# Interleaving the narrow matmuls with the wide ones in the gate/up units of an attention and FFN layer

**Profile.** One profiled execution on the slowest core, in us unless ns is written; L12 is line 12 of the kernel. 1 busy time (PEld: TensorE's weight loads), 2 busy tenths in 40 slices (PEclk: granted clock), 3 DMA queues, 4 the chain that ended last, 5 costly groups with the idle time before them and its releaser, 6 DMA issues.

```text
span 1710.9 us, 26075 instructions
## 1 busy us (share of the span) xinstructions
PE 1694.6 (99%) x9509; PEld 1481.8 (87%) x9509; DVE 1294.0 (76%) x1428; ACT 834.1 (49%) x1042; POOL 206.5 (12%) x325
## 2 busy tenths in 40 slices
PE   9999999999999999999999999999999999999997
PEld 7899999888888888888888888888887888888886
DVE  5877667537877777777777777777789978878886
ACT  6454454433444454544554545554455544444454
POOL 1010112001011111111111111111101000000043
PEclk9999999999999999999999999999999999999999
DMA  8745656832267777777777777677788876867854
GB/s 230 170 99 148 164 133 178 290 98 74 75 167 204 197 183 183 186 185 194 184 177 181 200 199 192 178 184 191 189 242 238 261 225 206 246 180 191 257 155 142
DMA packets 311346, 315.52 MB, mean 184 GB/s; under 512 B 10224, under 2 KB 259328, under 8 KB 305136
## 3 DMA queue, kind: packets, MB, share of 16 engines
q1 hardware_dynamic: 289856, 226.81, 43.3%
q0 software_dynamic: 18864, 81.27, 24.3%
q10 hardware_dynamic: 2560, 6.53, 1.1%
HBM read 205.83 MB, written 30.41 MB: 138 GB/s over the span
## 4 chain that ended last, share of the span: by engine, by line
PE 74%; DVE 1%; issue 0%; ACT 0%; DVEq 0%; POOLq 0%; POOL 0%; ACTq 0%
PE ps L2719 31%; PE ps L2770 23%; PE ps L2725 16%; PE ps L2703 2%; PE ps L2708 1%; PE ps L2685 1%; DVE split L2226 0%; PE ps L2689 0%; DVE down_slot L2235 0%; ACT split L1545 0%; DVE tmp L1718 0%; DVE split L1693 0%; PE ps L2414 0%; DVE xres L2251 0%; DVE operand_lo L2240 0%
## 5 line engine op out<-in xcount | busy, mean ns | idle before, releaser
L1445 ACT ACTIVATE split<-raw 128x1024 fp32r<-128x1024 f32 x295 | 312.1, 1058 | 342.4 <-DVE raw L2096 112.9
L2085 DVE TENSOR_TENSOR split<-raw,split 128x1024 fp32r<-128x1024 f32 x295 | 360.5, 1223 | 139.1 <-ACT split L1445 134.9
L2770 PE MATMUL ps<-split,operand_hi 128*128 128x512 f32 x1232 | 380.7, 390 | 1.0 <-DVE operand_lo L2240 0.8
L2770 PEld LDWEIGHTS ps<-split,operand_hi 128*128 128x128 f32 x1232 | 231.3, 188 | 51.0 <-DVE operand_lo L2240 1.2
L2719 PE MATMUL ps<-hT,split 128*128 128x512 f32 x984 | 246.4, 392 | 0.0
L2770 PE MATMUL ps<-split,operand_lo 128*128 128x512 f32 x616 | 239.8, 389 | 0.0
L1545 ACT ACTIVATE split<-down_slot 128x2048 fp32r<-128x2048 f32 (+1 forms) x84 | 148.6, 1774 | 177.5 <-PE ps L2770 87.6
L2719 PEld LDWEIGHTS ps<-hT,split 128*128 128x128 f32 x984 | 177.0, 189 | 31.7
L2226 DVE TENSOR_TENSOR split<-down_slot,split 128x2048 fp32r<-128x2048 f32 (+1 forms) x84 | 177.2, 2109 | 20.9 <-ACT split L1545 17.4
L2719 PE MATMUL ps<-oT,split 128*128 128x512 f32 x656 | 164.3, 392 | 0.0
L2725 PEld LDWEIGHTS ps<-hT,split 128*128 128x128 f32 x984 | 134.2, 190 | 9.6
(11 more groups left out here) (236 smaller groups left out, 2431.0 us busy)
## 6 DMA issues: line engine op xcount, KB each, us to landing
raw<-in_ffn_w_gate_up_dram SPq DMA_DIRECT2D x172, 512.0 KB, 4.8
raw<-raw POOLq DMA_DIRECT2D x99, 512.0 KB, 4.5
down_slot<-in_ffn_w_down_dram SPq DMA_DIRECT2D x32, 1024.0 KB, 7.4
a_sums<-pack SPq DMA_DIRECT2D x22, 1024.0 KB, 6.5
raw<-in_fox_w_in_dram SPq DMA_DIRECT2D x36, 512.0 KB, 4.3
down_slot<-down_slot POOLq DMA_DIRECT2D x16, 1024.0 KB, 7.4
operand_raw<-a_sums SPq DMA_DIRECT2D x28, 512.0 KB, 7.1
down_slot<-in_ffn_w_down_dram SPq DMA_DIRECT2D x16, 768.0 KB, 6.2
```

Source lines behind the costliest of these rows:

```text
L1445: nc.scalar.activation(ring(r, 0, n), source, ACT.Copy).then_inc(t_hi, 1)
L2085: nc.vector.tensor_tensor(ring(r, 1, n), source, f32(ring(r, 0, n)), ALU.subtract).then_inc(t_lo, 1)
L2770: ins = nc.tensor.matmul(banks[:, tile, :], operand[e][part][:, i, tile * P:(tile + 1) * P], down_ring(dn, part_of_t, e)[:, i * BANK:(i + ...
```

**Old kernel.**

| | before |
|---|---|
| time, median of 3 | 1713.14 us |
| the profiled execution: its time / its span | 1712.7 us / 1710.9 us |
| granted TensorE clock, mean | 0.998 of full |
| TensorE (PE) busy, share of span | 1694.6 us, 99% |
| PE weight loads (PEld) busy | 1481.8 us, 87% |
| VectorE (DVE) / ScalarE (ACT) busy | 76% / 49% |
| chain of waits: wide L2719 / down L2770 / narrow L2725 | 31% / 23% / 16% |
| gate/up units (L2719, L2725) | from 478 to 1280 us of the span |

**Reference program.**

```python
D_MODEL, SEQ, D_FF = 2048, 512, 5632
def _swiglu(h, w_gate_up, w_down):
    gu = h @ w_gate_up
    g, u = gu[..., :D_FF], gu[..., D_FF:]
    return (jax.nn.silu(g) * u) @ w_down
...
    x = x + y                            # y: the attention's output
    h = _rmsnorm(x, norm_ffn[i])
    x = x + _swiglu(h, ffn_w_gate_up[i], ffn_w_down[i])
return _rmsnorm(x, final_norm)
```

**Modification.** In `half_product` the narrow matmul of tile `k - ahead` now follows the wide matmul of tile `k`; `ahead` is 2, and 5 in half product 2. The order was W0..W7 N0..N7; it is now W0 W1 W2 N0 W3 N1 W4 N2 W5 N3 W6 N4 W7 N5 N6 N7, and in half product 2 W0..W5 N0 W6 N1 W7 N2..N7. PE's wait for the low part stands before N0 as it did, and `highs_read` is raised by W7 as it was. The matmuls and their operands are the same ones.

```diff
                 both = whole(bank_of(at, which))
+                ahead = 5 if e == 2 else 2
                 pe.wait_ge(t_hi, at.part(e))
-                for k in range(QK8):
-                    ins = nc.tensor.matmul(both, ring(at.r, 0, n)[:, k * P:(k + 1) * P],
-                                           tokens[2][:, :, k * HALF:(k + 1) * HALF],
-                                           start=e < 2 and k == 0, stop=False, skip_group_check=True)
-                ins.then_inc(highs_read, 1)
-                pe.wait_ge(t_lo, at.part(e))
-                for k in range(QK8):
-                    ins = nc.tensor.matmul(both[:, 0, :], ring(at.r, 1, n)[:, k * P:(k + 1) * P],
-                                           tokens[0][:, k * HALF:(k + 1) * HALF],
-                                           start=False, stop=k == QK8 - 1, skip_group_check=True)
-                ins.then_inc(product, 1)
+                for k in range(QK8 + ahead):
+                    if k < QK8:
+                        wide = nc.tensor.matmul(both, ring(at.r, 0, n)[:, k * P:(k + 1) * P],
+                                                tokens[2][:, :, k * HALF:(k + 1) * HALF],
+                                                start=e < 2 and k == 0, stop=False, skip_group_check=True)
+                    if k == QK8 - 1:
+                        wide.then_inc(highs_read, 1)
+                    if k == ahead:
+                        pe.wait_ge(t_lo, at.part(e))
+                    low = k - ahead
+                    if low >= 0:
+                        narrow = nc.tensor.matmul(both[:, 0, :], ring(at.r, 1, n)[:, low * P:(low + 1) * P],
+                                                  tokens[0][:, low * HALF:(low + 1) * HALF],
+                                                  start=False, stop=low == QK8 - 1, skip_group_check=True)
+                narrow.then_inc(product, 1)
```

**Estimate beforehand.** TensorE was taken to bound the gate/up units at an unchanged 2.79 us per half product; stalls at half product 3, 20 x 1.05 = 21 us, were added to the old time, giving 1733 us, 1698 to 1742 with 8 chances in 10.

**After the run.** New time over old: 1.016, so slower.

| | before | after |
|---|---|---|
| time, median | 1712.78 us (4 runs) | 1739.88 us (4 runs, 1738.87 to 1740.44) |
| ratio after / before | | 1.016, 95% interval 1.0147 to 1.0172 |
| the profiled execution: its time / its span | 1712.7 / 1710.9 us | 1740.44 / 1738.6 us |
| granted TensorE clock, mean | 0.998 | 0.998 |
| first wide matmul of the first gate/up half product to that of the last | 798.9 us | 825.9 us |

The change costs 27.1 us, and the stretch of the 287 gate/up half products is 27.0 us longer: all of it lies there, and the clock is the same.

The account below looks back on a forecast made before the run.

Parts of the forecast that it names:

- The pace of TensorE does not change: Gate/up units on TensorE: one half product still follows another every 2.79 us under the new order.
- The high places come free 0.6 us later: W7 in each half product: five narrow matmuls now stand before it, releasing the high place 5 x 0.119 = 0.6 us later.
- A stall of 1.05 us at half product 3 in the 20 units with three packing steps, 21 us: Half product 3: low part 3 ends 1.74 us in, wanted at 0.69; 20 x 1.05 = 21 us.
- Low part 2 shifted by 0.6 us: Half product 2: the chain to low part 2, shifted from 895.21, ends at 895.8, just where wanted; no loss counted.
- The rival, 27 us gained by loading narrow weights under wide matmuls: Gate/up narrow matmuls fall to half of 0.213 us, saving 27 us, ending at 1686 us; faster by over 0.2%: chance 0.27.

**Why the prediction was right, and what it missed.**

The prediction was slower, 1733 us (1713 + 21, which makes 1734), in a range of 1698 to 1742; measured were 1739.88. (A unit is seven half products, numbered 0 to 6. Wide matmuls use the high part of a weight block, which ScalarE makes, narrow ones the low part, which VectorE makes.) The main cause of the slowdown: in the gate/up units TensorE now stands waiting for the low part of the weights of half product 3, because the new order both asks for it sooner and releases the ring's high places later. The summed times from one half product's first wide matmul to the next one's show 18.4 of 27.0 us there, 7.3 more at half products 1 and 2, 1.3 at the other four; the cause of these 1.3 stays open. With the old order put back in half products 3 and 5 alone, and the new one in the other five, the kernel took 1713.37 us against 1712.65 before.

Point by point:

- **The pace of TensorE does not change: right.** Half product 4, where nothing waits, took 114.5 us in all before and 114.6 after, 2.79 us each. The reason given was that the matmul after a wide one starts 0.230 us later and the one after a narrow one 0.119, wherever the two kinds meet. In the kernel after, the medians where they meet are 0.233 and 0.117: a pair takes the same 0.35.
- **The high places come free 0.6 us later: right.** In half product 5 the wide matmuls end 2.45 us in, against 1.84. With the old order put back in half product 5 alone the kernel took 1722.24 us: 17.6 us came back from an edit that touches neither half product 2 nor 3, 14.9 of them at half products 1 to 3 of the next unit. The chain from that release to low part 2 of the next unit took 10.14 us, against 10.16 before.
- **A stall of 1.05 us at half product 3 in the 20 units with three packing steps, 21 us: right in mechanism, a little too large.** It measured 0.92 us each and 18.4 us in all. Two errors in it pull opposite ways, and that it came out so near is in part luck. Half product 3 itself starts later by what was lost at half products 1 and 2, so in one such unit of the kernel after low part 3 ends 1.50 us into it and not 1.74, 0.80 after it is wanted; and the hand-over from VectorE to the matmul and the next one adds about 0.16, which the forecast put at nothing. With the old order in half product 3 alone the kernel took 1719.91 us; with low part 3 formed ahead of the packing on VectorE, and the new order everywhere, 1723.73. The first takes the early need away, the second the queue on VectorE, and the stall at half product 3 goes either way (in the second kernel 3.1 us came up at half product 4 instead). The two effects share one wait: taking back the need gives 20.0 us, the release 17.6, both 26.5, and not 37.6.
- **Low part 2 shifted by 0.6 us ends "just where half product 2 wants it", so nothing is lost there: this is the step that failed.** It priced zero slack as zero cost, a term of 0 us that measured 7.3 (half products 1 and 2). By the trace of the kernel before, the shifted low part already comes 0.05 us too late: 895.81, wanted at 894.38 + 6 x 0.230 = 895.76. High part 2, whose own deadline the step left out, ends in that unit 0.05 us after half product 2 should start (908.90 against 908.85), and half product 2 starts 0.10 late. Low part 2 then ends at 910.24, and its first narrow matmul starts at 910.46, 0.22 us later: its weight load begins 0.06 us after the low part ends, and the matmul follows 0.16 us after the load's start. Over the 41 units that is 0.18 us a unit, and with 18.4 and 1.3 for the rest it makes the 27.0. With the release put back, 5.9 of the 7.3 went. How the loss divides between high part 2 and low part 2 is read from the trace; no run put the old order back in half product 2 alone.
- **The rival, 27 us gained by loading narrow weights under wide matmuls, did not show.** Its price rested on 0.213 us for a matmul of the down projection, taken from that line's share of the chain of waits. The distances between starts give 0.227 in the kernel before (seven in 1.59 us):

```profile
1300.41 1.75 PE L2770 MATMUL ps<-split,operand_hi 128*128 128x512 f32 x7
1302.00 0.39 PE L2770 MATMUL ps<-split,operand_lo 128*128 128x512 f32 x1
```

Half of that is 0.1135, so there were only 0.0055 x 8 x 287 = 13 us to gain and not 27. With 205 of 287 half products mixed and no stall left, the rival's share would have been 20 us at its own price and 9 at this one; measured was a ratio of 1.0005 (0.9995 to 1.0014).

A word on reading: the 12.9 us of idle PE on the profile's page of the kernel after would have explained half of the loss. The Trainium skill's page "Perfetto Trace Analysis", section "Tensor Engine Instruction (MATMUL, LD_WEIGHTS)", says that a matmul's end is estimated and not observed. This trace agrees: in that unit, half product 3 takes 3.78 us, 0.99 longer than before, of which the row shows 0.70 us of idle time. Distances between starts give the whole.

**What to carry to other kernels.**

When a consumer's order is changed, list for each buffer two times: when the consumer now releases it, and when it now wants the next one; both move, and they add up on the same wait. Follow each release around the whole ring, for the cost can come up several steps later: here the release in half product 5 was paid for in half products 1 to 3 of the next unit. A chain that ends "just in time" is not free: count the hand-over itself, and what the engine can no longer do ahead (here the load of the weights).

**What the runs showed of the hardware that was not expected.**

Where the low part came late, the load of the first narrow matmul's weights was held up with it. The timeline of PE's weight loads in the kernel after, around low part 2 (ends at 910.24) and low part 3 (ends at 913.36) of one unit:

```profile
910.30 0.19 PEld L2730 LDWEIGHTS ps<-oT,split 128*128 128x128 f32 x1
...
911.74 0.54 PEld L2721 LDWEIGHTS ps<-hT,split 128*128 128x128 f32 x3
913.42 0.19 PEld L2730 LDWEIGHTS ps<-hT,split 128*128 128x128 f32 x1 [1.13 <-DVE split L2085]
913.52 0.19 PEld L2721 LDWEIGHTS ps<-hT,split 128*128 128x128 f32 x1
913.64 0.19 PEld L2730 LDWEIGHTS ps<-hT,split 128*128 128x128 f32 x1
```

The loads began at 910.30 and 913.42: 0.06 us after the low part both times. Where nothing is late, a load starts together with the matmul before its own: the load at 913.64 starts with the wide matmul at 913.64, and in the gate/up units of the kernel before each of the 4,591 loads that follow another matmul of these units does so to within 0.01 us. The next wide matmul started at 913.64, 0.22 us after the narrow one's recorded start and not the usual 0.12: the stall cost about 0.1 us more than the wait for the low part. That this is the load, which can no longer lie under the matmul before it, is read from these rows and was not tried by itself.

The mixed order also leaves the excess over the plain column count where it was. The Trainium skill's page "TensorE: Matmul & The Clock Gate", section "Back-to-back issue gap", lists, for matmuls taken by themselves, 518 cycles for 512 columns and 262 for 256, from which 216 and 109 ns at 2.4 GHz are an estimate; for a stream of weight loads and matmuls of 512 columns it gives about 131 ns. The rows here have 230 and 119 in the gate/up units, and 227 for the 512 columns of the down projection, at a granted clock of 0.998 of full; the measured distances decide. Why they are longer was not tried.
